# The late two thirds of the modulation vector on POOL and ACT instead of TensorE, in a gated retention encoder

**Trace summary.** The page is one execution under the profiler, slowest core; times in us unless marked ns, Lnnn a source line. Parts: engine busy times, 40 slices in busy tenths (PEclk is TensorE's granted clock), DMA queues, the critical chain, the costliest instruction groups (busy, mean ns, idle before and its releaser), DMA issues.

```text
span 2652.9 us, 32272 instructions
## 1 busy us (share of the span) xinstructions
PE 2610.1 (98%) x12220; PEld 2130.9 (80%) x12220; DVE 1574.2 (59%) x2055; ACT 987.5 (37%) x1430; POOL 1259.5 (47%) x844
## 2 busy tenths in 40 slices
PE   7999999999999999999999999999999999999998
PEld 4787888888778888878878888888887788888886
DVE  3663657376796666675848273645768655556434
ACT  5111111114654545555621111111246555555443
POOL 1121244225467777755652212122363877775645
PEclk9999999999999999999999999999999999999998
DMA  8415133205225554497631212121251333325764
GB/s 329 152 33 204 48 117 112 86 28 161 79 92 167 168 169 136 167 340 243 187 133 41 77 32 76 42 81 53 75 152 31 105 119 103 97 98 176 214 194 147
DMA packets 296345, 335.76 MB, mean 127 GB/s; under 512 B 15872, under 2 KB 189312, under 8 KB 294144
## 3 DMA queue, kind: packets, MB, share of 16 engines
q1 hardware_dynamic: 293312, 323.22, 37.5%
q10 hardware_dynamic: 2880, 10.49, 1.1%
HBM read 258.15 MB, written 75.50 MB: 126 GB/s over the span
## 4 chain that ended last, share of the span: by engine, by line
PE 89%; DVE 4%; ACT 2%; issue 1%; DMA 1%; POOL 1%; SPq 1%; POOLq 0%; DVEq 0%; ACTq 0%
PE ps L914 26%; PE ps L883 23%; PE ps L1075 14%; PE ps L1252 12%; PE ps L970 5%; PE ps L1007 1%; PE ps L1307 1%; PE ps L1282 1%; PE ps L1306 1%; PE ps L1118 1%; PE ps L1319 1%; POOL y_sq L1832 1%; PE ps L1139 1%; PE ps L1293 1%; DVE sq L2059 0%
## 5 line engine op out<-in xcount | busy, mean ns | idle before, releaser
L1857 POOL TENSOR_TENSOR f_w<-f_ring,f_w 128x512 fp32r<-128x512 f32 x434 | 596.4, 1380 | 395.8 <-ACT f_w L1462 390.8
L914 PE MATMUL ps<-hc_hi,f_w 128*128 128x512 f32 x2240 | 690.5, 389 | 3.6 <-ACT u_act L1538 2.9
L1813 POOL TENSOR_TENSOR w_split<-w_raw,w_split 128x1024 fp32r<-128x1024 f32 x88 | 223.9, 2548 | 677.8 <-ACT w_split L1383 677.8
L883 PE MATMUL ps<-h_hi,w_split 128*128 128x512 f32 x1792 | 500.8, 394 | 0.0
L914 PEld LDWEIGHTS ps<-hc_hi,f_w 128*128 128x128 f32 x2240 | 420.0, 188 | 93.3 <-ACT u_act L1538 3.7
L914 PE MATMUL ps<-hc_lo,f_w 128*128 128x512 f32 x1120 | 435.7, 389 | 0.0
L1075 PE MATMUL ps<-act_ring,f_w 128*128 128x512 f32 x1848 | 421.3, 390 | 1.6 <-DVE act_ring L2173 1.6
L1075 PEld LDWEIGHTS ps<-act_ring,f_w 128*128 128x128 f32 x1848 | 346.7, 188 | 75.1 <-issue 2.7
L883 PEld LDWEIGHTS ps<-h_hi,w_split 128*128 128x128 f32 x1792 | 332.1, 188 | 83.7 <-issue 17.2
L1462 ACT ACTIVATE f_w<-f_ring 128x512 fp32r<-128x512 f32 x434 | 269.8, 623 | 246.1 <-POOL f_ring L1867 109.7
L1252 PE MATMUL ps<-w_split,h_hi 128*128 128x512 f32 x1024 | 321.4, 395 | 5.6 <-DVE h_lo L2046 5.6
(11 more groups left out here) (210 smaller groups left out, 3226.1 us busy)
## 6 DMA issues: line engine op xcount, KB each, us to landing
f_ring<-in_w_up SPq DMA_DIRECT2D x160, 256.0 KB, 3.2
f_ring<-gated_out SPq DMA_DIRECT2D x154, 256.0 KB, 3.0
w_raw<-in_w_in SPq DMA_DIRECT2D x56, 512.0 KB, 4.2
gated_out<-gated_up SPq DMA_DIRECT2D x44, 512.0 KB, 4.1
f_ring<-down_sums SPq DMA_DIRECT2D x88, 256.0 KB, 3.0
gated_out<-t_gated SPq DMA_DIRECT2D x22, 768.0 KB, 6.1
f_ring<-in_w_down SPq DMA_DIRECT2D x66, 256.0 KB, 3.3
ada_late<-in_w_ada SPq DMA_DIRECT2D x16, 1024.0 KB, 5.7
```

The costliest lines, as they stand in the source:

```text
L883: ins = pe.matmul(ps[:, slot, b * HALF:(b + 1) * HALF], w[:, w_slot, col:col + P], a[:, k, b * HALF:(b + 1) * HALF], start=first and n == ...
L914: ins = pe.matmul(ps_row[:, half_of(bank)], a[:, cols], b, start=i in (0, 1, 3) and k == 0 and n == 0, stop=k == KQ - 1 and n == 2, skip_g ...
L1813: pool.tensor_tensor(w_lo[:, ws, :], w_raw[:, i % 2, :], w_hi[:, ws, :].bitcast(F32), ALU.subtract).then_inc(lo_done.sem, 1)
L1857: pool.tensor_tensor(piece_slot(q)[:, 1, :], piece_raw(q), piece_slot(q)[:, 0, :].bitcast(F32), ALU.subtract).then_inc(piece_lo.sem, 1)
```

**Timings so far.**

| | before |
|---|---|
| time, median of 3 runs | 2654.26 us (2651.96 to 2657.63) |
| the profiled execution | 2654.68 us, span 2652.9 us |
| TensorE busy | 2610.1 us, 98% |
| DVE busy | 1574.2 us, 59% |
| ACT busy | 987.5 us, 37% |
| POOL busy | 1259.5 us, 47% |
| granted TensorE clock, mean | 0.996 |
| chain that ended last | PE 89%, DVE 4%, ACT 2%, POOL 1% |

**Task.**

```python
# two sequences of 1024 tokens, width 1024, each with one conditioning row c (1024)
mod = silu(c) @ w_ada + b_ada                # w_ada is 1024 x 6144
shift1, scale1, gate1, shift2, scale2, gate2 = split(mod, 6)
h = rmsnorm(x, g_mix) * (1 + scale1) + shift1        # the first third of mod
q, k, v, g_sw, p, gate_a, gate_b = split(h @ w_in)
...                                          # retention, pooling, gates -> merged
x = x + gate1 * (merged @ w_out)             # from here on the late two thirds
h2 = rmsnorm(x, g_ffn) * (1 + scale2) + shift2
u = dwconv(h2 @ w_up); act, lin = split(u)
x = x + gate2 * ((gelu(act) * lin) @ w_down)
y = rmsnorm(x, g_final)
```

**Patch.** The late part of w_ada arrives transposed (`w_late`, 4096 x 1024, made on the host), so that a tile holds 128 outputs by 1024 inputs. silu(c) is built on all partitions for both sequences. For each of the 32 tiles, POOL multiplies it with silu(c) of each sequence, and ACT sums each product along its rows into a column of `modT`. The list LATE_SLOTS says after which weight block of which pair a tile's work stands: none in pair 0 but one at its end, ten in each of pairs 1 and 2 and eleven in pair 3. The buffers lie where x transposed of the first sequence was, so that is loaded again in pair 3. The products and transposes of TensorE, and the waits on them, go.

```diff
-ADA_PARTS = 3
-ADA_SLOT = (0, 0, 3, 3)
-LATE_RING = 3
+ADA_SLOT = 0
+LATE_TILES = 4 * D // P
+LATE_RING = 4
+LATE_SLOTS = [(0, 10)] + [(pr, i) for pr in (1, 2) for i in (0, 1, 2, 2, 3, 3, 4, 4, 10, 10)] + [(3, i) for i in (0, 1, 2, 2, 3, 3, 4, 4, 5, 6, 6)]
+
+
+def late_tiles(pr, i):
+    return [n for n, slot in enumerate(LATE_SLOTS) if slot == (pr, i)]
...
-        ada_late = [at(f"ada_late{n}", kib, [P, ADA_COLS]) for n, kib in enumerate((96, 104, 204))]
-        ada_rows_late = at("ada_rows_late", 212, [P, HALF])
+        silu_rows = at("silu_rows", 0, [P, N_SEQ, D])
+        late_rows = [at(f"late_rows{n}", 8 + 4 * n, [P, D]) for n in range(LATE_RING)]
+        late_prod = [at(f"late_prod{n}", 24 + 4 * n, [P, D]) for n in range(2)]
+        tanh_rows = at("tanh_rows", 24, [P, N_SEQ, D])
...
-            def late_tile(part, k):
-
-                n = (part - 1) * KC + k
-                if n == 0:
-                    sp.wait_ge(ada_used, 2 * KC)
-                if n == 2:
-                    sp.wait_ge(*hlo_done.at(("first", 0, 0), KC + 4))
-                if n == KC:
-                    sp.wait_ge(*merged_stored(0, 0))
+            def late_load(n):
+
                 if n >= LATE_RING:
-                    sp.wait_ge(late_used, n - LATE_RING + 1)
-                sp.dma_start(ada_late[n % LATE_RING][:, :],
-                             w_ada_v[:, k, part * ADA_COLS:(part + 1) * ADA_COLS]).then_inc(ada_in[n % LATE_RING], 16)
+                    sp.wait_ge(late_sum, 2 * (n - LATE_RING) + 2)
+                sp.dma_start(late_rows[n % LATE_RING][:, :], w_late[n * P:(n + 1) * P, :]).then_inc(ada_in[n % LATE_RING], 16)
...
-                        if seq == 0 and pr < ADA_PARTS - 1:
-                            for k in {3: (0, 1, 2), 6: (3, 4, 5), 7: (6, 7)}.get(i, ()):
-                                late_tile(pr + 1, k)
+                        if seq == 0 and pr == 0 and i == 3:
+                            sp.wait_ge(*hlo_done.at(("first", 0, 0), KC + 4))
+                            for s in range(N_SEQ):
+                                sp.dma_start(silu_rows[:, s, :], c_row[s, :].partition_broadcast(P)).then_inc(vec_in, 16)
+                        for n in late_tiles(pr, i) if seq == 0 else ():
+                            late_load(n)
+                        if seq == 0 and pr == 3 and i == 9:
+                            sp.wait_ge(late_sum, 2 * LATE_TILES)
+                            for k in range(KC):
+                                sp.dma_start(xT[0][:, k, :], xt[k * P:(k + 1) * P, :]).then_inc(xt_in[k].sem, 16)
...
-            def late_product(where, k):
-
-                part = where[2] + 1
-                n = (part - 1) * KC + k
-                if k == 0:
-                    pe.wait_ge(*v_done.at(where, 3))
-                pe.wait_ge(ada_in[n % LATE_RING], 32 + 16 * (n // LATE_RING + 1))
-                ada_rows_product(part + 1, k, ada_late[n % LATE_RING]).then_inc(late_used, 1)
...
-                        elif seq == 0 and pr < ADA_PARTS - 1:
-                            pe.wait_ge(mod_based, pr + 3)
...
-                    in_p, in_gs0 = {}, {}
-                    if seq == 0 and pr < ADA_PARTS - 1:
-                        in_p = {4 + k: functools.partial(late_product, where, k) for k in range(4)}
-                        in_gs0 = {k: functools.partial(late_product, where, 4 + k) for k in range(4)}
-                        in_gs0[6] = functools.partial(ada_turn, pr + 2)
                     pe.wait_ge(*v_done.at(where, 1))
-                    unit(where, 4, "P", in_p)
+                    unit(where, 4, "P")
                     pe.wait_ge(*v_done.at(where, 2))
-                    unit(where, 5, "GS0", in_gs0)
+                    unit(where, 5, "GS0")
...
+            def late_total(where, i):
+
+                _, seq, pr = where
+                for n, s in itertools.product(() if seq else late_tiles(pr, i), range(N_SEQ)):
+                    of_seq = late_rows[n % LATE_RING] if s else late_prod[n % 2]
+                    act.wait_ge(late_mul, 2 * n + s + 1)
+                    act.activation(of_seq[:, :], of_seq[:, :], ACT.Copy, scale=0.5,
+                                   accum_out=modT[:, s, 16 + n:17 + n]).then_inc(late_sum, 1)
...
+                        late_total(where, 1)
                         act.wait_ge(*q_block.at(where, 1))
                         split(where, 3)
+                        late_total(where, 2)
                     act.wait_ge(*q_block.at(where, 2))
                     split(where, 4)
+                    late_total(where, 3)
+                    late_total(where, 4)
+                    if seq == 0 and pr == 0:
+                        act.wait_ge(vec_in, 48)
+                        act.activation(tanh_rows[:, :, :], silu_rows[:, :, :], ACT.Tanh, scale=0.5).then_inc(sil_tanh, 1)
                     act.wait_ge(*dec_arg.at(where, 6))
                     act.activation(dec[:, :, :], dec[:, :, :], ACT.Exp).then_inc(dec_done.sem, 1)
...
+                    late_total(where, 5)
...
+                    late_total(where, 6)
...
+                    late_total(where, 10)
...
+                        late_total(("mix", seq, pr + 1), 0)
...
+            def late_product(where, i):
+
+                _, seq, pr = where
+                for n in () if seq else late_tiles(pr, i):
+                    rows = late_rows[n % LATE_RING][:, :]
+                    if n == 0:
+                        pool.wait_ge(sil_step, 5)
+                    if n >= 2:
+                        pool.wait_ge(late_sum, 2 * (n - 2) + 1)
+                    pool.wait_ge(ada_in[n % LATE_RING], 32 + 16 * (n // LATE_RING + 1))
+                    pool.tensor_tensor(late_prod[n % 2][:, :], rows, silu_rows[:, 0, :], ALU.mult).then_inc(late_mul, 1)
+                    pool.wait_ge(late_mul, 2 * n + 1)
+                    pool.tensor_tensor(rows, rows, silu_rows[:, 1, :], ALU.mult).then_inc(late_mul, 1)
+
+            def silu_of_rows():
+
+                pool.wait_ge(sil_tanh, 2)
+                pool.tensor_scalar(tanh_rows[:, :, :], tanh_rows[:, :, :], 1.0, None, ALU.add).then_inc(sil_step, 1)
+                pool.wait_ge(sil_step, 4)
+                pool.tensor_tensor(silu_rows[:, :, :], silu_rows[:, :, :], tanh_rows[:, :, :], ALU.mult).then_inc(sil_step, 1)
...
+                        if seq == 0 and pr == 0 and i == 10:
+                            silu_of_rows()
+                        late_product(where, i)
                         if seq == 0 and pr == 2 and i in (2, 5, 8, 10):
                             out_unit_sums((2, 5, 8, 10).index(i))
                     if pr < PAIRS - 1:
                         for i in range(2):
                             remainder(("mix", seq, pr + 1), i)
+                            late_product(("mix", seq, pr + 1), i)
...
+                if where[0] == "out" and seq == 0 and n in (0, 3):
+                    dve.wait_ge(*xt_in[d].at(where, 16))
...
+            def late_part():
+
+                dve.wait_ge(late_sum, 2 * LATE_TILES)
+                dve.tensor_tensor(modT[:, :, 16:48], modT[:, :, 16:48],
+                                  vecT[:, R_BADA + 16:R_BADA + 48].unsqueeze(1).to_broadcast([P, N_SEQ, 32]),
+                                  ALU.add).then_inc(mod_based, 1)
+                dve.wait_ge(mod_based, 3)
+                take_gain(32, R_GFFN)
+                dve.wait_ge(mod_ready, 3)
...
-                    if seq == 0 and pr < ADA_PARTS - 1:
-                        copy_ada(pr + 2)
-                        add_bias(pr + 2)
-                        dve.wait_ge(mod_based, pr + 3)
-                        if pr == 1:
-                            take_gain(32, R_GFFN)
-                            dve.wait_ge(mod_ready, 3)
...
+                    if seq == 0 and pr == PAIRS - 1:
+                        late_part()
```

More of the change, by code:

```diff
@@ L202, in constants, with encoder_program @@
     return c
-def encoder_program(nc, x, xt, vec, conv, w_ada, w_in, decay_f, decay_b, w_pool, w_out, w_up, w_down, consts, y):
+def encoder_program(nc, x, xt, vec, conv, w_ada, w_late, c_row, w_in, decay_f, decay_b, w_pool, w_out, w_up, w_down, consts, y):
     ctx = ExitStack()
@@ L344, in encoder_program @@
         ada_used = sem("ada_used")
-        late_used = sem("ada_late_used")
+        late_mul = sem("late_rows_multiplied")
+        late_sum = sem("late_rows_summed")
         ada_rows_set = sem("ada_rows_set")
@@ L357, in encoder_program @@
         x_squared = tally("x_squared", 0, first=TT, swap=TT)
-        xt_in = [tally(f"xt_in{k}", 0, first=16, swap=16) for k in range(KC)]
+        xt_in = [tally(f"xt_in{k}", 0, first=16, out=16, swap=16) for k in range(KC)]
         sq_done = tally("sq_done", 0, mid=2 * KC)
@@ L736, in out_unit_load @@
                     sp.wait_ge(unit_out, 16 * u)
-                else:
-                    sp.wait_ge(mod_based, 4)
                 for l in range(2):
@@ L1132, in _, with ada_rows_product @@
```

(32 more changed lines are left out.)

**Outcome.** Change in run time: +0.53%.

The kernel after takes 2669.8 us (median of 4 runs) against 2655.9 us before: ratio 1.0053, 95% interval 1.0038 to 1.0068. The change makes it slower by 14 us, where 2647 us was forecast.

The account below looks back on a forecast made before the run. TensorE was taken to bound the first sequence's mix stage: 2654.3 us, less 19 us of work leaving it, plus 12 us of new waits, gives about 2647 us, range 2635 to 2661 us.

Parts of the forecast that it names:

- What leaves TensorE, 19 us, all on the path: Mix stage, first sequence: late products 17.0 us, transposes 1.2 us and small waits leave TensorE, about 19 us, all on path.
- POOL's passes, 2.4 to 2.9 us, ACT's of 1.05 us: Late work, 64 passes per engine: POOL 2.59 us on average, ACT 1.05 us; some 160 and 67 us in all.
- The other side named in the prediction: q, k, v: POOL passes of 2.87 us make last sums 8 us late; pair 0 loses 3 us; 2662 us; slower: 0.21.
- TensorE waits about 4 us for v in each of pairs 1, 2 and 3, 12 us in all: Before the p block: TensorE ends near 234 us, POOL about 235.5, ACT about 238; some 4 us per pair, 12 in all.
- A wait costs its length: Implied at the p block in pairs 1 to 3: the sum adds only the waits themselves, 12 us.
- POOL's work is off the path but for ACT's sums: Mix stage: some 160 us of POOL fits on an idle engine; only the order within q, k and v is in question.
- The second load of x and the loads of the tiles cost nothing: Pair 3: the second load of x falls where a block load has more than 20 us to spare; no loss in the sum.

**Why the prediction was wrong.**

The main cause of the outcome: POOL finishes its products of q, k and v after TensorE has finished q, k and v, and ACT's queue holds the sums of these products ahead of the copy of v that TensorE waits for before its next block, p. TensorE then stands 5.2, 10.6 and 5.3 us in the three pairs and starts again at half clock behind each stand. With the sums of the last two tiles of q, k and v in each pair moved behind the copies of v, and nothing else changed, the kernel took 2650.7 us instead of 2669.8, and these waits were gone. That order is the larger part of the loss, not all of it: POOL's passes also slow DVE and with it the copy of q, which made TensorE wait 4.9 us in the kernel after and 11.8 us with the sums moved.

The account, at the first matmul of the out stage: it starts at 618.7 us before, at 597.6 us with the loads but no products and sums, and at 633.9 us after. So 21.1 us of TensorE were freed and 36.3 us were lost. Waits are 26.0 us of this: 21.1 for v, 4.9 for the copy of q. The slow clock behind them is another 11.0 us: 8.2 us in the p blocks behind the three waits, by their lengths (13.6, 13.9 and 13.4 us instead of 10.9), and 2.8 us behind the fourth, where the granted clock was 0.50 (from the first matmul of the scores to the first of the out stage the kernel after takes 73.2 us, the one without products and sums 70.4). That makes 37.0; the kernel after was 0.7 us ahead of the other at 140 us, before any of it.

- **What leaves TensorE, 19 us, all on the path.** This held. With products and sums left out and all loads kept, the kernel took 2635.7 us against 2655.0 before: 19.3 us. At the start of the out stage it was 21.1 us; some 1.5 us of that was lost again in a stretch of half clock at 1350 us.
- **POOL's passes, 2.4 to 2.9 us, ACT's of 1.05 us.** This held too: means of 2.69 and 2.54 us on POOL and 1.06 us on ACT. The other side named in the prediction, passes stretched to 2.87 us throughout, isn't what happened, nor were 3 us lost in pair 0, where TensorE had no wait from 60 us on; that its time, 2662 us, was nearer is luck.
- **TensorE waits about 4 us for v in each of pairs 1, 2 and 3, 12 us in all.** The mechanism was right, and this term of the sum was mis-sized: it measured 21.1 us. In pairs 1 and 3 the wait was 5.2 and 5.3 us, near the forecast. In pair 2 it was 10.6 us, since the count of POOL's work was taken from pair 1: in pair 2 POOL also makes four sums for w_out between its tiles, 5.4 us. With these narrowed to 16 columns the wait there was 6.3 us and the kernel took 2665.9 us.
- **A wait costs its length.** This was implied, and it failed as a step, not only in size. While TensorE stood, the granted clock fell from 1.00 to 0.50, the 1.2 GHz level, and the block behind each wait for v took 2.5 to 3.0 us more. On 21.1 us of waits that is 8.2 us more, none of it in the sum.
- **POOL's work is off the path but for ACT's sums.** This step failed too. The prediction let DVE slow POOL and did not ask what POOL does to DVE. A DVE sum of two operands in SBUF, 0.41 us alone, took 2.6 us when a POOL pass had begun. In pair 3 the DVE steps ahead of the copy of q took 14.7 us instead of 8.5, the copy came late, and TensorE waited 4.9 us. With the three tiles left out whose products POOL makes beside these steps, that wait was gone and the kernel took 2664.5 us.
- **The second load of x and the loads of the tiles cost nothing.** This held: with the products and sums left out and the loads kept, TensorE had no wait from 60 to 640 us.

In numbers the sum was 2654 - 19 + 12; at the out stage the trace has 21 in the place of 19 and 36 in the place of 12. Of the 24 us between these last two some 9 are the longer waits for v (21.1 instead of 12), 5 the wait for the copy of q, and the rest the clock.

With the sums moved and the three tiles left out together the kernel took 2643.1 us, 7 us more than without products and sums (2635.7 us). In the profiled executions it is 6.2 us (2640.2 against 2634.0): 4.2 us are waits, 3.9 of them for the copy of q in pair 2, and some 1.6 us are the slow clock behind that one, 211.6 us instead of 210.1 from the first matmul of the scores in pair 2 to the first of the out stage.

What stays open: the last microsecond by which pair 2 waits longer for v, and why the clock fell at 1350 us in the kernel without products and sums.

**What to carry to other kernels.**

Work moved to an idle engine has to meet the first deadline in every queue that it crosses, and busy shares don't show this: here, in pair 1, 3 us of lateness on POOL became, through ACT's queue, a wait of 5 us of TensorE and with the slow clock a loss of 8 us. Put an operation that waits on a slow producer behind everything in its queue that the bottleneck engine needs, and count the queue's work anew for each iteration: pair 2 had 5.4 us more of it than pair 1. Price each wait of TensorE with the slow clock that follows, and a run of POOL passes with the DVE operations that it holds up.

**What the runs showed of the hardware.**

A POOL pass and a DVE operation that reads two operands from SBUF did not run side by side here; the later one waited out the earlier. The timeline of pair 1, and below it of pair 3, kernel after:
```profile
217.62 2.41 POOL L1906 TENSOR_TENSOR late_rows<-late_rows,silu_rows 128x1024 f32<-128x1024 f32 x1
217.83 0.69 DVE L2404 TENSOR_TENSOR bufA<-ps,cst 128x512 f32<-128x512 f32 x1 [12.12 <-PE ps L1246]
...
222.46 2.40 POOL L1906 TENSOR_TENSOR late_rows<-late_rows,silu_rows 128x1024 f32<-128x1024 f32 x1
222.59 2.56 DVE L2415 TENSOR_TENSOR rot<-bufA,bufB 128x256 f32<-128x256 f32 x1
...
225.26 0.69 DVE L2404 TENSOR_TENSOR bufA<-ps,cst 128x512 f32<-128x512 f32 x1
...
546.70 3.27 POOL L1906 TENSOR_TENSOR late_rows<-late_rows,silu_rows 128x1024 f32<-128x1024 f32 x1
```
The sum begins 0.13 us after the POOL pass at 222.46 and ends 0.3 us after it, at 225.15; alone it takes 0.41 us. It goes the other way too: the POOL pass at 546.70 began while DVE's first pool step of pair 3 still ran, to 547.72, and took 3.27 us instead of 2.40. The rotation's products, with one operand in PSUM, take 0.69 us under a POOL pass (217.83) and without one (225.26). But one operand in SBUF doesn't keep every operation free: the two tensor_scalar operations that write kdp, which read one tensor from SBUF, took 5.04 us in pair 3 under POOL passes and 0.88 us with the three tiles left out. The Trainium skill, SBUF — State Buffer, section Who interferes with whom, states this as an exclusive lock: a DVE instruction with two inputs in SBUF contends with a GpSimd instruction that reads SBUF, and one with at most one such input, outside the 2-port modes, does not. This trace agrees on both, with 2.56 and 0.69 us.

TensorE's clock: a stand of 5.2 us was enough for the block behind it to start at half rate, two matmuls in 1.22 us instead of 0.62. With the sums moved and the three tiles left out so was one of 3.9 us, with a granted clock of 0.74 over the 6.6 us behind it. With the stand of 5.2 us taken away the same stretch, 222 to 228 us, had a granted clock of 1.00 instead of 0.79.
